# Joining the modulation stage and the projection stage of a hybrid encoder layer

## Time and profile before

| what | us |
|---|---|
| median of 3 runs | 1665.49 (1663.28 to 1667.08) |
| profiled execution, time | 1661.88 |
| profiled execution, span of the core | 1660.2 |

### The profile page before, as it was taken

The page is one execution under the profiler, slowest core; times in us unless marked ns, Lnnn a source line. Parts: engine busy times, 40 slices in busy tenths (PEclk is TensorE's granted clock), DMA queues, the critical chain, the costliest instruction groups (busy, mean ns, idle before and its releaser), DMA issues. The chain is left out here.

```text
span 1660.2 us, 24873 instructions
## 1 busy us (share of the span) xinstructions
PE 1491.1 (90%) x8102; PEld 1214.0 (73%) x8102; DVE 1180.9 (71%) x1927; ACT 923.2 (56%) x1410; POOL 296.5 (18%) x327
## 2 busy tenths in 40 slices
PE   7499999969998899997999729999999999999964
PEld 1377787759998687786888627888888888888731
DVE  3556666646675788786644367988988998898748
ACT  3221211138886677775322117887888788788721
POOL 2211010112111244443000000111111111110043
PEclk9699999979998999999999859999999999999987
DMA  9534545354655512211322466999999999999665
GB/s 366 192 133 145 165 159 189 119 187 126 141 138 125 190 33 73 77 52 49 115 114 101 163 235 223 394 406 404 411 402 401 411 404 402 405 403 404 261 248 220
DMA packets 172934, 381.14 MB, mean 230 GB/s; under 512 B 34232, under 2 KB 85800, under 8 KB 172852
## 3 DMA queue, kind: packets, MB, share of 16 engines
q1 hardware_dynamic: 160164, 334.43, 55.5%
q0 software_dynamic: 7648, 27.31, 4.4%
q10 hardware_dynamic: 5040, 18.35, 2.8%
HBM read 320.80 MB, written 59.24 MB: 229 GB/s over the span
## 5 line engine op out<-in xcount | busy, mean ns | idle before, releaser
L2163 DVE TENSOR_TENSOR exp_w_lo<-ahead_raw,exp_w_hi 128x1024 fp32r<-128x1024 f32 x376 | 438.1, 1221 | 51.6 <-ACT exp_w_hi L2099 47.3
L2099 ACT CAST exp_w_hi<-ahead_raw 128x1024 fp32r<-128x1024 f32 x376 | 367.8, 1050 | 51.1 <-PEq L1731 29.0
L607 PE MATMUL prj_pp<-in_w_hi,prj_hT_hi 128*128 128x512 f32 (+1 forms) x400 | 151.1, 378 | 2.4 <-DVE prj_hT_lo L488 2.4
L607 PE MATMUL prj_pp<-in_w_lo,prj_hT_hi 128*128 128x512 f32 (+1 forms) x400 | 148.6, 372 | 0.0
L607 PE MATMUL prj_pp<-in_w_hi,prj_hT_lo 128*128 128x512 f32 (+1 forms) x400 | 148.2, 371 | 0.0
L2060 POOL COPY exp_rows<-route_tokens 128x1 int32 (+1 forms) x30 | 34.2, 1141 | 441.4 <-PE exp_txp L2225 441.4
L2241 PE MATMUL exp_pa<-exp_w_hi,exp_xT_hi 128*128 128x512 f32 x256 | 104.5, 408 | 5.0 <-DVE exp_xT_lo L2167 5.0
L1292 DVE CUSTOM_DVE_ANT_0 gqa_s<-gqa_sc,gqa_zero 128x1024 f32<-128x1024 f32 (+1 forms) x80 | 83.7, 1059 | 31.2 <-PE gqa_sc L1400 24.9
L2241 PE MATMUL exp_pb<-exp_w_hi,exp_xT_hi 128*128 128x512 f32 x256 | 102.1, 399 | 3.8 <-DVE exp_w_lo L2163 3.8
L2241 PE MATMUL exp_pb<-exp_w_lo,exp_xT_hi 128*128 128x512 f32 x256 | 101.9, 398 | 0.0
L2241 PE MATMUL exp_pa<-exp_w_hi,exp_xT_lo 128*128 128x512 f32 x256 | 101.8, 398 | 0.0
(11 more groups left out here) (321 smaller groups left out, 3519.0 us busy)
## 6 DMA issues: line engine op xcount, KB each, us to landing
ahead_raw<-in_w SPq DMA_DIRECT2D x376, 512.0 KB, 6.0
prj_ring<-in_w_ada SPq DMA_DIRECT2D x32, 512.0 KB, 4.8
y<-exp_y ACTq DMA_DIRECT2D x32, 512.0 KB, 6.8
mod_ring<-in_w_in SPq DMA_DIRECT2D x16, 576.0 KB, 6.2
mod_ring<-in_w_ada SPq DMA_DIRECT2D x16, 512.0 KB, 7.8
prj_ring<-in_w_adaf SPq DMA_DIRECT2D x16, 512.0 KB, 4.6
y<-ahead_raw SPq DMA_DIRECT2D x5, 1536.0 KB, 8.2
in_x<-in_x_all SPq DMA_DIRECT2D x10, 512.0 KB, 4.1
```

The source lines that it names most:

```text
L607: mm = pe.matmul(pp[PLACE_OF[t, n] % 4][:, 0:hi - lo], a[:, b, k, :], w[:, k, lo:hi], start=(k == 0 and w is w_hi and a is hT_hi), stop=(k ...
L2099: act.copy(w_hi[:, to, :], src).then_inc(hi_done, 1)
L2163: dve.tensor_tensor(w_lo[:, to, :], raw_at(e, c)[0], w_hi[:, to, :].bitcast(F32), ALU.subtract).then_inc(lo_done, 1)
```

```diff
-def stage_modulation(nc, retired, w_hi, w_lo, cT, first, x_all, c_all, w_ada, b_ada, ln1_g, w_in, rope_tab, qn_g, kn_g, mods):
...
+    NSLICE = 8
+    PIECES = [(n, k, 2) for n in range(4) for k in range(0, KC, 2)] + [(4, k, 4) for k in range(0, KC, 4)]
+    LOADS = [(0, k, 2) for k in range(0, KC, 2)] + [(n, k, 4) for n in range(1, 4) for k in range(0, KC, 4)] + [(4, 0, KC)]
+    LOW_ON_POOL = [g for g, (n, k, _) in enumerate(PIECES) if n < 4 and k == 6]
+    LOW_ON_DVE = [g for g in range(len(PIECES)) if g not in LOW_ON_POOL]
...
+        def split_low(eng, g, made):
+
+            ks, cols = piece(g)
+            eng.wait_ge(w_hi_ready, g + 1)
+            eng.tensor_tensor(w_lo[:, ks, cols], raw[:, ks, cols], w_hi[:, ks, cols].bitcast(F32), ALU.subtract).then_inc(made, 1)
...
+            sp.dma_start(c_sb, c_all).then_inc(c_loaded, 16)
+            w_vec = w_ada.rearrange("(p k) n -> p k n", k=KC)
+            for i in range(NSLICE):
+                v, r = divmod(i, 2)
+                sp.dma_start(slices[i], w_vec[:, 4 * r:4 * r + 4, v * HALF:(v + 1) * HALF]).then_inc(slice_loaded[i], 16)
+                if i == 1:
+                    load_x(0, 0)
+                    load_rope(0, 0)
+                    sp.dma_start(a1[:], ln1_g[:].unsqueeze(0).to_broadcast([P, D])).then_inc(gain_loaded, 16)
+            w_proj = w_in.rearrange("(p k) n -> p k n", k=KC)
+            for i, (n, k, w) in enumerate(LOADS):
+                ks, cols = slice(k, k + w), slice(*BLOCKS[n])
+                sp.dma_start(raw[:, ks, cols], w_proj[:, ks, cols]).then_inc(w_loaded[i], 16)
+                if i == 5:
+                    load_x(1, 1)
+                    load_rope(1, 1)
...
             rstd_of(0, 0)
+            split_low(pool, LOW_ON_POOL[0], w_lo_pool)
+            pool.wait_ge(other_kept, 4)
+            for i in range(4):
+                v, half = divmod(i, 2)
+                pool.dma_start(mods[1:2, v, half * HALF:(half + 1) * HALF], rows1[i]).then_inc(other_stored, 16)
 
             def body(t, b, u, s_next, last):
                 if not last:
                     rstd_of(t + 1, 1 - b)
+                if t == 0:
+                    for g in LOW_ON_POOL[1:]:
+                        split_low(pool, g, w_lo_pool)
...
+            keep_sum(0)
+            act.wait_ge(cT_ready, 1)
+            keep_sum(1)
+            keep_shift(0)
+            keep_shift(1)
+            keep_sum(2)
+            keep_sum(3)
+            for g in range(3):
+                split_w(g)
             split_hi(0, 0)
+            split_w(3)
...
                 for n in order(last):
                     lo, hi = BLOCKS[n]
+                    if t == 0:
+                        for g, (block_of, _, _) in enumerate(PIECES):
+                            if block_of == n + 1:
+                                split_w(g)
                     act.wait_ge(proj_ready[n], t + 1)
...
+            for half in range(2):
+                to = halves(h[:])[half]
+                dve.wait_ge(spread_ready, 3 + half)
+                dve.scalar_tensor_tensor(out=to, in0=pm[half][:], scalar=1.0, in1=halves(gained)[half], op0=ALU.add, op1=ALU.mult
+                                         ).then_inc(first_mul, 1)
+                dve.wait_ge(first_mul, half + 1)
+                dve.wait_ge(sh1_kept, half + 1)
+                step = dve.tensor_tensor(to, to, halves(sh1[:])[half], ALU.add)
+            step.then_inc(h_ready, 1)
+            for g in LOW_ON_DVE[:2]:
+                split_low(dve, g, w_lo_dve)
             split_lo(0, 0)
+            split_low(dve, LOW_ON_DVE[2], w_lo_dve)
...
             def body(t, b, u, s_next, last):
                 if not last:
                     make_h(t + 1, 1 - b, u + b, s_next)
                 for n in order(last):
+                    if t == 0:
+                        for g in LOW_ON_DVE:
+                            if PIECES[g][0] == n + 1:
+                                split_low(dve, g, w_lo_dve)
...
+            def vector_slice(i):
+                v, r = divmod(i, 2)
+                pe.wait_ge(slice_loaded[i], 16)
+                for j in range(KS):
+                    k = 4 * r + j
+                    mm = pe.matmul(pp[v][32 * j:32 * j + 32, :], cT[:, 2 * k:2 * k + 32], slices[i][:, j, :],
+                                   start=(r == 0 and j > 0), stop=(r == 1))
+                mm.then_inc(slice_used, 1)
+
+            def spread_vector(i):
+
+                pe.wait_ge(summed_kept, i + 1)
...
+                pe.matmul(pm[i % 2][:], spread, summed[i], start=True, stop=True).then_inc(spread_ready, 1)
+
+            def other_vector(i):
+                pe.matmul(pp[i][0:1, :], other, summed[i], start=True, stop=True).then_inc(other_ready, 1)
...
+            vector_slice(0)
+            vector_slice(1)
+            vector_slice(2)
+            vector_slice(3)
+            spread_vector(0)
+            spread_vector(1)
+            other_vector(0)
+            other_vector(1)
+            vector_slice(4)
+            vector_slice(5)
+            vector_slice(6)
+            spread_vector(2)
+            vector_slice(7)
+            spread_vector(3)
             transposes(0)
+            other_vector(2)
+            other_vector(3)
...
+                        if t == 0 and (n, k) in at:
+                            g = at[n, k]
+                            if g in LOW_ON_POOL:
+                                pe.wait_ge(w_lo_pool, LOW_ON_POOL.index(g) + 1)
+                            else:
+                                pe.wait_ge(w_lo_dve, LOW_ON_DVE.index(g) + 1)
                         for a, w in ((hT_hi, w_hi), (hT_hi, w_lo), (hT_lo, w_hi)):
```

More of the change, by code:

```diff
@@ L242 @@
[L242 to L260, removed]
@@ L264, in stage_projection @@
-def stage_projection(nc, retired, w_hi, w_lo, cT, first, x_all, mods, rope_tab, w_ada, b_ada, w_adaf, b_adaf, ln2_g, lnf_g, q_dram, k_dram, v_dram):
-    CW, KS, NR = 256, 4, 2
+def stage_projection(nc, retired, x_all, c_all, mods, rope_tab, w_ada, b_ada, w_adaf, b_adaf, ln1_g, ln2_g, lnf_g, qn_g, kn_g, w_in,
+                     q_dram, k_dram, v_dram):
+    CW, KS, NR = 256, 4, 2
+    NSLICE = 8
[3 more added lines that the diff above has]
+    LOW_ON_DVE = [g for g in range(len(PIECES)) if g not in LOW_ON_POOL]
@@ L266, in stage_projection @@
     with ExitStack() as ctx:
         m = Memory(nc, ctx, "prj", retired)
-        x, rope, a1, sh1, gqk = first.x, first.rope, first.a1, first.sh1, first.gqk
-        x_loaded, rope_loaded, mods_loaded = first.x_loaded, first.rope_loaded, first.mods_loaded
+        with ExitStack() as plain:
+            below = Memory(nc, plain, "plain", retired)
+            plain_hi, raw = below.sb("w_hi", [P, KC, IN_COLS]), below.sb("w_lo", [P, KC, IN_COLS])
+            plain_hT, plain_hL = below.sb("hT_hi", [P, 4, HALF]), below.sb("hT_lo", [P, 2, D])
@@ new lines, in stage_projection @@
+        w_hi, w_lo = m.sb("w_hi", [P, KC, IN_COLS], F32R), m.sb("w_lo", [P, KC, IN_COLS], F32R)
+        hT_hi, hT_lo = m.sb("hT_hi", [P, 2, KC, P], F32R), m.sb("hT_lo", [P, 2, KC, P], F32R)
+        cT = m.sb("cT", [P, 2 * KC + 32])
+        x, rope = m.sb("x", [P, 2, D]), m.sb("rope", [P, 2, 160])
+        a1, sh1, gqk = m.sb("a1", [P, D]), m.sb("sh1", [P, D]), m.sb("gqk", [P, 2, HD])
+        x_loaded, rope_loaded = m.sems("x_loaded", 2), m.sems("rope_loaded", 2)
+        mods_loaded = m.sem("mods_loaded")
@@ L270, in stage_projection @@
         h = m.sb("h", [P, D])
-        hT_hi, hT_lo = m.sb("hT_hi", [P, 2, KC, P], F32R), m.sb("hT_lo", [P, 2, KC, P], F32R)
         stage = m.sb("stage", [P, IN_COLS - WA])
@@ L303, in stage_projection, with piece @@
         group_added, group_moved = m.sem("group_added"), m.sem("group_moved")
-        block = m.block()
+        gained = plain_hL[:, 1]
+        slices = [ring[:].rearrange("p r k n -> p (r k n)").rearrange("p (k n) -> p k n", n=HALF), plain_hT[:]]
+        slices += [plain_hi[:, 4 * r:4 * r + 4, HALF * at:HALF * (at + 1)] for at in (3, 1, 2) for r in range(2)]
+        bias = [plain_hi[0:1, 2 * v:2 * v + 2, 0:HALF] for v in range(2)]
+        rows1 = [plain_hi[0:1, i, 3 * HALF:4 * HALF] for i in range(4)]
+        summed = [stage[:, 0:512], stage[:, 512:1024], stage[:, 1024:1536], sq[:]]
+        spread, other = t1[:, 0:P], t1[:, P:P + 1]
+        pair, c_sb = m.sb("pair", [1, 32]), sh1[0:2, :]
+        names = ("c_loaded", "silued", "pad_made", "cT_ready", "cT_copied", "spread_made", "pair_made", "first_bias", "gain_loaded",
+                 "slice_used", "summed_kept", "spread_ready", "sh1_kept", "gained_ready", "first_mul", "other_ready", "other_kept", "other_stored",
+                 "a1_made", "w_hi_ready", "w_lo_dve", "w_lo_pool")
+        (c_loaded, silued, pad_made, cT_ready, cT_copied, spread_made, pair_made, first_bias, gain_loaded,
+         slice_used, summed_kept, spread_ready, sh1_kept, gained_ready, first_mul, other_ready, other_kept, other_stored,
```

(136 more changed lines are left out.)

## The result

The changed kernel takes 1652.44 us (median of 4 runs, 1651.39 to 1652.98) against 1666.28 us for the kernel before beside it (1663.28 to 1670.46). The ratio is 0.9921, 95% interval 0.9906 to 0.9936: 13.8 us less. The forecast was 1643 us, within 1634 to 1652. The direction came true, the size did not: 23 us less had been forecast, and the time lies 0.4 us above the range. The profiled execution took 1652.98 us with a span of 1651.2 us.

What follows compares the result with a forecast made beforehand. The prediction took memory to bound the vectors at the start and TensorE the projection stage after them. First matmul 28 us earlier less 5 us in tile 0 makes 23 us saved: 1643 us, range 1634 to 1652.

Steps and rivals of the forecast that it cites:

- Vectors bound by memory, at 8 us of TensorE work: Kernel start: eight vector slices cost TensorE 8 us instead of 30, then wait for memory, to about 26.5 us.
- First projection matmul at 37 us: Start of the projection: its first matmul comes at about 37 us, 28 us earlier.
- The chain behind the last slice: Between last vector slice and first projection matmul: matmuls, sum, spread, h, transposes and splits take about 10 us.
- Tile 0 gives back 5 us: Token tile 0 of the projection: TensorE waits perhaps 5 us in all, given back from the 28 us.
- Loading keeps up: Tile 0: a block of weights loads in 5.1 us, while two blocks took 12.7 us of TensorE.
- VectorE and GpSimd slow each other: Tile 0: four meetings add up to 8 us; slowing throughout, the strongest way to slower, gives about 1668 us (slower: 0.02).
- The later stages only move earlier: Behind tile 0: later tiles and stages only move earlier, so nothing more is gained or lost there.

## Why the time fell by 13.8 us and not by 23

The forecast had three terms: the first projection matmul 28 us earlier, 5 us of it given back in tile 0 (from the first projection matmul to that of token tile 1), nothing lost later. Measured were 25.4 us, 9.6 given back, and 2.0 lost later, which makes 13.8: the misses are 2.6, 4.6 and 2.0 us. The largest, and the step that failed, is tile 0.

**Main cause of what was measured.** TensorE's work on the two vectors was cut from about 30 us, by computing them in four column groups at once, to less than their weights take to load, so that the projection starts at 39.6 instead of 65.0 us. Shown by taking the column groups alone back: the same joined kernel with each product over the whole width took 3.60 us for a slice instead of 1.07, started its projection at 57.3 us, and took 1668.9 us, 1.0027 times the kernel before (1.0014 to 1.0040). So 17.7 of the 25.4 us at the first matmul depend on the groups. Joining the stages and loading by column block save the other 7.7 us up to there, and without the groups tile 0 took 40.1 us, 10.3 more than before, so these two alone gain nothing.

**Vectors bound by memory, at 8 us of TensorE work: right.** The forecast was 1 us a slice; the last slices took 1.07, the first two 1.94 and 1.75, and TensorE waited for the last ones (1.61 us before the seventh, 0.60 before the last).

**First projection matmul at 37 us: 2.6 us too early.** What was mis-sized is when the last slice is there: the forecast was 26.5 us, from about 9.4 MB at 411 GB/s; TensorE could take it at 30.76. Memory moved 361 GB/s from 12 to 20 us and 391 from 20 to 28, not 411. And 10.51 MB had been moved by 31 us, 1.0 MB more than the slices, tile 0 and the gain: these must be mostly weights of `w_in`, whose loads are issued from 19.38 us on, while slices are still under way. As an estimate, 1.0 MB at 411 GB/s is 2.4 us of the 4.3 us delay, and the lower rate the rest. The chain behind the last slice took 8.8 us, against about 10 forecast, so the miss is all in the stream, and the shorter chain made good part of it by luck. In five further kernels that differ only behind this point the last slice was taken at 29.5 to 30.3 us and the first projection matmul came at 37.8 to 38.9, so some 0.7 to 1.7 us of the 2.6 may be the scatter of single executions. What share of the lower rate comes from the shorter rows of the new loads (512 columns instead of 1024) was not tried.

**Tile 0 gives back 5 us: mis-sized, it gives back 9.6.** Tile 0 took 29.7 us before and 39.3 after. TensorE was busy 29.7 us of it before, and 31.5 after, with 7.8 us of idle time. The forecast counted the extra work of VectorE (13 further pieces; there are 11) and its meetings with GpSimd, spread out. The trace shows one pause of 7.3 us before block 1, and the forecast had not asked in what order VectorE's program does its work. Tile 1's norm stands ahead of block 1's low parts and needs GpSimd, which first issues four small stores. And one pause costs more than its length: TensorE started tile 0 at the full clock, and after the pause its matmuls followed each other every 0.43 us instead of 0.23 until about 59 us. The rows of the changed kernel (engines' busy time, then granted clock, memory's share, GB/s):

```profile
39.57:45.70 6.13, 5.92 (x25) 4.34 (x24) 5.65 (x5) 2.85 (x4) 3.56 (x4) 1.00 1.06 377
45.70:53.10 7.40, 0.12 (x2) 0.04 (x1) 5.84 (x4) 6.34 (x8) 5.18 (x6) 0.70 1.06 383
53.10:61.80 8.70, 8.38 (x24) 6.00 (x24) 8.46 (x9) 0.00 (x0) 2.07 (x1) 0.66 0.87 292
61.80:78.90 17.10, 17.10 (x114) 13.65 (x114) 12.69 (x19) 9.02 (x12) 4.72 (x3) 1.00 0.40 133
```

The granted clock is 1.00 (2.4 GHz) in block 0, and 0.66 on the mean of the 8.7 us behind the idle stretch, where it rises from the lower level (1.2 GHz) to the upper one. In the kernel before, tile 0 too began at the lower level, for 2.7 us (granted clock 0.50 from 64.98 to 67.70 us).

**"Loading keeps up": wrong, and hidden.** The forecast set the 5.1 us in which a block of weights loads against the time of a block's matmuls, and left out the slots of the later vectors in the same queue. With block 1 split ahead of tile 1's norm, the pause before block 1 fell to 0.7 us, but TensorE then stood 6.5 us for the first two slots of the later vectors, and tile 0 took 39.4 us as before. Their loads stand behind all of `w_in` in the queue. With these two loads moved ahead of blocks 2 to 4 as well, no wait over 1.7 us was left, tile 0 took 35.5 us, and the stage's last high x high matmul came at 331.3 instead of 335.6 us. Even then ScalarE's splits waited 6.4 us in all for weights of `w_in`. With the loads moved alone, the pause of 7.3 us stayed, tile 0 took 38.8 us and the stage ended at 335.4. So two waits stood one behind the other, and taking away either alone leaves tile 0 within 0.5 us of what it was.

**VectorE and GpSimd slow each other: right in kind, and the smaller part of the pause.** With nothing split on GpSimd VectorE's add of 3.26 us (the shift in tile 1's norm) took 1.23, the pause shrank from 7.3 to 4.8 us and tile 0 from 39.3 to 37.7. The order alone took the pause to 0.7 us, but tile 0 gained nothing by it, as the wait for the slots came in its place. The page "SBUF — State Buffer" of the Trainium skill, section "Who interferes with whom", says that a VectorE instruction with two SBUF inputs and a GpSimd instruction that reads SBUF share a port, and that the one that comes second waits until the other is done. The changed kernel's trace agrees: VectorE's add began at 48.55 us, GpSimd's piece, under way since 47.85, was busy until 50.72, and 2.17 us of waiting with 1.23 of work make 3.4; it took 3.26.

**"The later stages only move earlier": roughly right, with a scatter that the forecast left out.** The lead is 15.8 us at tile 1, 16.0 at the start of the dilated stage, and 13.8 in the medians of the whole kernel. In the profiled pair alone only 9.0 are left. The trace shows 2.7 us lost in the dense attention (from its first to its last score matmul 219.2 us before, 221.9 after, mean granted clock 0.98 and 0.97 over that stretch) and 3.5 us in the output projection. There TensorE stood 2.60 us instead of 0.56 for a step of VectorE that followed a load of `mods`, and then went on at the slower pace. The same code from the stage's last high x high matmul to the end took between 1307.8 and 1315.6 us in the profiled runs of all kernels here, the shortest of them in the kernel without column groups, so this isn't owed to one edit. What sets it in a given run stays open. It is also why no variant of tile 0 could be ranked by whole times when they lay 4 us apart.

## What to carry to other kernels

When stages are joined, walk through each engine's program in order, for the first tile, and ask of each instruction what it waits for: a sum of busy times doesn't show that needed work stands behind something that comes late. If taking one wait away brings nothing, look at what TensorE waits for next before the theory is dropped, since a queue of loads may hold the next item right behind. When a product has only two useful columns, compute it in column groups and add up the groups by a matmul that also spreads the result over the partitions.

## What the runs showed of the hardware

- Four products of 512 columns in four column groups at once cost 1.07 us (a slice); one after another over the whole width they cost 3.60 us, 3.4 times as much.
- A pause of TensorE costs more than itself: after 7.3 us of idle time the matmuls ran at 0.43 us each instead of 0.23 from 53.1 to about 59 us.
- The first TensorE work of the kernel ran at half the later pace though the records grant the full clock: the four bias products of one row took 7.00 us for 8 records, and the first two slices 1.94 and 1.75 us instead of 1.07. In the kernel before, the first products were likewise 0.85 us apart and later 0.43. It cost nothing here, as TensorE had caught up before the last slices; the reason wasn't tried.
- The vectors' loads of 1 MB, issued back to back, took 15.1 us (median) from issue to landing, where the 512 KB loads of the kernel before took 7.8. Some 1.0 MB of loads issued from 19.38 us on had been moved before the last slice, issued earlier, could be used at 30.76 us: a later load shares the stream with those before it. That it slows them is inferred from the bytes, and was not tried by itself.
- A VectorE add of 128x1024 with both inputs in SBUF took 1.23 us with no piece on GpSimd, and 3.26 us when GpSimd's piece of 2.87 us was under way.
